# Key panels of the memory in split form, through the ring of weight panels

### What is the reference?

```python
m = rms_norm(mem, mem_norm_w[layer])                       # 256 rows x 1024
mkv = jnp.einsum('bmd,de->bme', m, w_mem_kv[layer])        # 1024 x 1024 weights
mk, mv = jnp.split(mkv, 2, axis=-1)                        # 4 key panels, 4 value panels
```

### Which lines change?

The key panels become panels 0 to 3 of the ring and the value panels 4 to 7; all later panels move up by four. ScalarE makes the high parts of the key panels between its work on the memory's norm and on x. VectorE makes the low parts of key panels 0 and 3, GpSimd those of 1 and 2. TensorE multiplies each key panel in 24 split matmuls, from the split memory that was already made for the value panels. The key panels 2 and 3 are loaded ahead of x. The value panels load behind x, each once the low part of the key panel in its slot is made, and the small constants behind them. The four buffers of the key panels are gone.

```diff
--- before.py
+++ after.py
@@ -28,7 +28,7 @@
 
 
 MEMS = 8
-V_P, IN_P, WOUT_P, UP1_P = 0, 4, 52, 68
+K_P, V_P, IN_P, WOUT_P, UP1_P = 0, 4, 8, 56, 72
 DOWN1_P = UP1_P + UP
 MIX_P = DOWN1_P + 24
 OUT2_P = MIX_P + 56 + 12
@@ -215,6 +215,8 @@
         out[MEM_O + i] = n
         if i >= 4:
             panel[V_P + i - 4] = n + (i % 2 == 0)
+        else:
+            panel[K_P + i] = n
     for i in range(48):
         n += 1
         out[IN_O + i] = panel[IN_P + i] = n
@@ -325,8 +327,6 @@
         f = at("f", ar + 4096, [P, HEADS, ROWS])
         tot = at("tot", ar + 6144, [P, HEADS, ROWS])
         memg = at("memg", ar, [P, KT, ROWS])
-        memk = at("memk", ar + 8192, [P, 3, 1024])
-        memk3 = at("memk3", ar + 21504, [P, 1024])
         memgh = at("memgh", ar + 2048, [P, KT, ROWS], f32r)
         memgl = at("memgl", ar + 4096, [P, KT, ROWS], f32r)
         mixh = at("mixh", ar, [P, 16, ROWS], f32r)
@@ -518,7 +518,6 @@
         mg_high = sem("mg_high")
         mg_low = sem("mg_low")
         raw_ready = [sem(f"raw_ready{i}") for i in range(RING)]
-        mem_weights = [sem(f"mem_weights{i}") for i in range(4)]
         mem_high = sem("mem_high")
         mem_low = sem("mem_low")
         clock_tile = sem("clock_tile")
@@ -577,10 +576,6 @@
 
             return 8 + WEIGHED[n] + [kk in tiles for tiles in TILES[n]].index(True) + 1
 
-        def mem_panel(i):
-
-            return memk[:, i, :] if i < 3 else memk3[:]
-
         def hcol(w):
             return slice(LEN - w, LEN)
 
@@ -599,17 +594,26 @@
         @block.sync
         def _(sp):
             sp.dma_start(vec[:, 0:VECS], a["vec"]).then_inc(vec_in, 16)
-            sp.dma_start(memx[:, 0:2, :], a["mem"][:, 0:2, :]).then_inc(mem_in[0], 16)
-            sp.dma_start(mem_panel(0), a["mem_panels"][0]).then_inc(mem_weights[0], 16)
+            def weights(p):
+
+                sp.dma_start(raw[:, p % RING, :], a["panels"][p]).then_inc(raw_ready[p % RING], 16)
+
+            def memory(j):
+
+                sp.dma_start(memx[:, 2 * j:2 * j + 2, :], a["mem"][:, 2 * j:2 * j + 2, :]).then_inc(mem_in[j], 16)
+
+            memory(0)
+            weights(K_P)
             for j in range(1, 4):
-                sp.dma_start(memx[:, 2 * j:2 * j + 2, :], a["mem"][:, 2 * j:2 * j + 2, :]).then_inc(mem_in[j], 16)
-            sp.dma_start(mem_panel(1), a["mem_panels"][1]).then_inc(mem_weights[1], 16)
+                memory(j)
+            weights(K_P + 1)
             sp.dma_start(ones[:], a["ones"]).then_inc(ones_in, 16)
+            weights(K_P + 2)
+            weights(K_P + 3)
             sp.dma_start(h[:, :, META:LEN], a["x"]).then_inc(x_in, 16)
-            sp.dma_start(mem_panel(2), a["mem_panels"][2]).then_inc(mem_weights[2], 16)
-            sp.dma_start(mem_panel(3), a["mem_panels"][3]).then_inc(mem_weights[3], 16)
             for r in range(RING):
-                sp.dma_start(raw[:, r, :], a["panels"][r]).then_inc(raw_ready[r], 16)
+                sp.wait_ge(lo_ready, K_P + r + 1)
+                weights(V_P + r)
             for name, dst in (("wglr", wglr[:]), ("upw", upw[:]), ("wba", wba[:]), ("masks", masks[:]), ("ident", ident[:]),
                               ("tri", tri[:]), ("lvl", lvl[:]), ("eye17", eye17[:]), ("fmat", fmat[:]), ("sel", sel[:]), ("meta", h[:, :, 0:META])):
                 sp.dma_start(dst, a[name]).then_inc(more_in, 16)
@@ -632,7 +636,7 @@
                         sp.wait_ge(lo_ready, g * 12 + (first + n - RING + 1))
                         sp.dma_start(raw[:, r, 0:size], a["down"][row][:, lo:lo + size]).then_inc(raw_ready[r], 16)
 
-            panels(RING, DOWN1_P, RING)
+            panels(IN_P, DOWN1_P, IN_P)
             down(0, DOWN1_P)
             panels(MIX_P, DOWN2_P, MIX_P - 24)
             down(1, DOWN2_P)
@@ -675,6 +679,9 @@
                 split[0] += count
 
             nc.gpsimd.memset(lnt[:, 0:ROWS], 1.0).then_inc(clock_tile, 1)
+            skip(K_P)
+            ahead(K_P + 2 - LEAD)
+            skip(K_P + 3)
             ahead(V_P)
             skip(IN_P)
             ahead(IN_P)
@@ -816,7 +823,11 @@
                 if kk % 2 == 0:
                     act.wait_ge(mem_in[kk // 2], 16)
                 A(memg[:, kk, :], memx[:, kk, :], ACT.Identity, scale=vcol("mem_norm", kk)).then_inc(mem_gained, 1)
+                if kk == 1:
+                    ahead(K_P - LEAD)
+            ahead(K_P + 1 - LEAD)
             squares(0)
+            ahead(K_P + 3 - LEAD)
             act.wait_ge(x_in, 16)
             squares(1)
             ahead(V_P - LEAD + 1)
@@ -1198,9 +1209,12 @@
                 CP(memgh[:, two, :], memg[:, two, :]).then_inc(mem_high, 1)
                 dve.wait_ge(mem_high, j + 1)
                 TT(memgl[:, two, :], memg[:, two, :], memgh[:, two, :].bitcast(f32), ALU.subtract).then_inc(mem_low, 1)
+                if j == 0:
+                    low_panel(K_P)
 
             dve.wait_ge(vec_in, 16)
             add_squares(0)
+            low_panel(K_P + 3)
             lb = vec[:, VEC_AT["lb"]:VEC_AT["lb"] + 4]
 
             TT(lb_m, lb, lb, ALU.subtract).then_inc(lb_shifted, 1)
@@ -1914,20 +1928,14 @@
 
             def mem_output(i):
 
-                o = MEM_O + i
-                pe.wait_ge(mem_weights[i], 16)
-                if o >= 4:
-                    pe.wait_ge(bank_free[o % 4], o // 4)
-                for kk in range(KT):
-                    if i == 0:
-                        pe.wait_ge(mem_gained, kk + 1)
-                    ins = M(pb[o % 4][:, 0:ROWS], mem_panel(i)[:, P * kk:P * kk + P], memg[:, kk, :],
-                            start=kk == 0, stop=kk == KT - 1)
-                ins.then_inc(passed, 1)
+                o, p = MEM_O + i, K_P + i
+                open_output(o, p)
+                products(pb[o % 4], p % RING, [(kk, kk) for kk in range(KT)], memgh, memgl, 0, ROWS, True, True,
+                         lambda kk: pe.wait_ge(mem_low, kk // 2 + 1)).then_inc(passed, 1)
 
             def mem_rows(i):
 
-                r = V_P + i - 4
+                r = (V_P + i - 4) % RING
                 pe.wait_ge(mem_low, 4)
                 pe.wait_ge(lo_ready, V_P + i - 4 + 2)
                 for rt in range(2):
@@ -2441,7 +2449,7 @@
     w_out = pack(x["w_out"], 16).reshape(8, P, 2, 1024)
     w_out = np.stack([w_out[i, :, half] for i, half in W_OUT])
     mem_panels = pack(x["w_mem_kv"], KT)
-    panels = np.concatenate([mem_panels[4:]] + [pack(p, KT) for p in (hf, gk, gq, hq, xq, gate, gv, hi)]
+    panels = np.concatenate([mem_panels] + [pack(p, KT) for p in (hf, gk, gq, hq, xq, gate, gv, hi)]
                             + [w_out, up(x["ffn1_wi_2"]), np.stack(mixer), pack(x["w_out_2"], KT), up(x["ffn2_wi_2"])])
     down = np.concatenate([pack(x["ffn1_wo_2"], FT), pack(x["ffn2_wo_2"], FT)])
 
@@ -2456,7 +2464,7 @@
              "dconv": columns(x["dn_conv_w_2"], 12), "dn_norm": columns(x["dn_norm_2"], 1),
              "a_log": np.broadcast_to(x["dn_A_log_2"].reshape(1, 8), (P, 8)),
              "dt_bias": np.broadcast_to(x["dn_dt_bias_2"].reshape(1, 8), (P, 8))}
-    arrays = {"panels": panels, "mem_panels": mem_panels[:4], "down": down, "x": rows(x["x"]), "mem": rows(x["mem"]), "meta": rows(x["meta_tokens_2"]),
+    arrays = {"panels": panels, "down": down, "x": rows(x["x"]), "mem": rows(x["mem"]), "meta": rows(x["meta_tokens_2"]),
               "vec": np.concatenate([table[n] for n in VEC_AT], 1), "upw": np.concatenate([x["gla_w_gate_up"]] * 2),
               "wglr": glr.reshape(KT, P, 16).transpose(1, 0, 2), "wba": ba.reshape(KT, P, 16).transpose(1, 0, 2),
               **constants()}
```

### What did one profiled run look like?

How to read it: one execution, slowest core, us unless ns; L and a number is a source line. 1 busy time by engine, 2 the same in 40 slices (tenths; PEclk the granted TensorE clock), 3 DMA queues, 4 the chain that set the end, 5 groups by cost and what they waited for, 6 DMA issues and landing times.

```text
span 1004.9 us, 21464 instructions
## 1 busy us (share of the span) xinstructions
PE 982.8 (98%) x8087; PEld 966.3 (96%) x8087; DVE 554.2 (55%) x984; ACT 488.1 (49%) x759; POOL 749.3 (75%) x586
## 2 busy tenths in 40 slices
PE   9999999999999999999999989999999999999996
PEld 7999999999999999999999889999999999999996
DVE  4946994457644444601874873466657574445103
ACT  6634334356564444444566834443264664444541
POOL 2896666657999888999389745667449549999993
PEclk9999999999999999999999989999999999999998
DMA  8564334443555555565454232343326736655661
GB/s 302 188 203 133 113 123 142 127 127 107 185 182 187 172 176 168 158 187 183 128 170 145 85 105 85 127 148 106 87 84 188 238 110 198 191 195 177 186 178 56
DMA packets 48346, 154.50 MB, mean 154 GB/s; under 512 B 6060, under 2 KB 11188, under 8 KB 48280
## 3 DMA queue, kind: packets, MB, share of 16 engines
q1 hardware_dynamic: 46128, 151.20, 48.5%
q10 hardware_dynamic: 2152, 2.38, 0.7%
HBM read 151.46 MB, written 2.10 MB: 153 GB/s over the span
## 4 chain that ended last, share of the span: by engine, by line
PE 82%; DVE 11%; ACT 3%; POOL 1%; issue 1%; DMA 1%; SPq 0%; DVEq 0%; ACTq 0%
PE panel L1830 67%; PE panel L1888 3%; POOL wlo L655 1%; DMA memk<-in_mem_panels 1%; PE aux L2256 1%; PE aux L2267 1%; DVE s L1330 1%; PE panel L1924 1%; PE aux L2229 1%; PE aux L2297 1%; PE aux L2306 1%; DVE tmp L1128 1%; DVE tmp L1228 1%; DVE k L1269 1%; DVE h L1134 1%
## 5 line engine op out<-in xcount | busy, mean ns | idle before, releaser
L655 POOL TENSOR_TENSOR wlo<-raw,whi 128x512 fp32r<-128x512 f32 x546 | 724.4, 1356 | 233.4 <-ACT whi L752 205.7
L1830 PE MATMUL panel<-xh,whi 128*128 128x256 f32 (+2 forms) x1440 | 415.9, 289 | 2.0 <-DVE xl L1117 1.3
L1830 PE MATMUL panel<-xh,wlo 128*128 128x256 f32 (+2 forms) x1440 | 409.3, 284 | 0.0
L1830 PE MATMUL panel<-xl,whi 128*128 128x256 f32 (+2 forms) x1440 | 409.1, 284 | 0.0
L752 ACT ACTIVATE whi<-raw 128x1024 fp32r<-128x1024 f32 x280 | 294.1, 1054 | 200.9 <-PE panel L1830 169.5
L1830 PEld LDWEIGHTS panel<-xh,whi 128*128 128x128 f32 x1440 | 272.8, 189 | 4.2 <-DVE xl L1117 1.6
L1830 PEld LDWEIGHTS panel<-xh,wlo 128*128 128x128 f32 x1440 | 272.9, 190 | 0.0
L1830 PEld LDWEIGHTS panel<-xl,whi 128*128 128x128 f32 x1440 | 272.2, 189 | 0.1
L1830 PE MATMUL panel<-hh,wlo 128*128 128x272 f32 (+1 forms) x352 | 100.5, 286 | 0.0
L1830 PE MATMUL panel<-hh,whi 128*128 128x272 f32 (+1 forms) x352 | 100.2, 285 | 0.0
L1830 PE MATMUL panel<-hl,whi 128*128 128x272 f32 (+1 forms) x352 | 99.9, 284 | 0.0
(11 more groups left out here) (357 smaller groups left out, 1570.2 us busy)
## 6 DMA issues: line engine op xcount, KB each, us to landing
raw<-in_panels SPq DMA_DIRECT2D x232, 512.0 KB, 3.5
raw<-in_down SPq DMA_DIRECT2D x32, 448.0 KB, 3.3
raw<-in_down SPq DMA_DIRECT2D x16, 512.0 KB, 3.6
memk<-in_mem_panels SPq DMA_DIRECT2D x4, 512.0 KB, 7.8
memx<-in_mem SPq DMA_DIRECT2D x4, 256.0 KB, 5.8
h<-in_x SPq DMA_DIRECT2D x1, 1024.0 KB, 8.8
spill<-h ACTq DMA_DIRECT2D x1, 1024.0 KB, 5.9
h<-spill ACTq DMA_DIRECT2D x1, 1024.0 KB, 7.2
```

Of the source, the lines that this page charges most:

```text
L655: ins = nc.gpsimd.tensor_tensor(wlo[:, slot, half], raw[:, slot, half], whi[:, slot, half].bitcast(f32), ALU.subtract)
L1830: ins = M(bank[:, 0:w], wt[:, slot, P * t:P * t + P], x[:, kk, c0:c0 + w], start=first and m == 0 and n == 0, stop=last and m == len(pairs ...
```

### What were the times without the change?

| what | value |
|---|---|
| time, median of 3 | 1006.2 us (1006.05 to 1006.91) |
| the profiled execution | 1006.72 us, span 1004.9 us |
| PE busy | 982.8 us (98%) |
| POOL busy | 749.3 us (75%) |
| DVE busy | 554.2 us (55%) |
| ACT busy | 488.1 us (49%) |
| HBM read | 151.46 MB, 153 GB/s over the span |

### What did the forecast say?

The prediction took the start to be bounded by when the input projection can run at full rate, through key panels, root and scaling of x; 1006.2 + 2.1 = 1008.3 us, range 1006.0 to 1010.2.

### What happened to the run time?

New time over old: 1.0067, so slower.

The changed kernel takes 1013.1 us (median of 4 runs, 1012.61 to 1014.5) against 1006.56 us (1006.05 to 1007.15) of the kernel before in the same measurement: ratio 1.0067, 95% interval 1.005 to 1.0084. It is slower by 6.5 us. The profiled execution took 1012.61 us with a span of 1010.8 us, 5.9 us longer than the span before.

The account below looks back on a forecast made before the run.

Parts of the forecast that it names:

- the scaling of x: VectorE's scaling of x, behind ScalarE's root: forecast to start at 26.7 us against 24.50 before, 2.2 us later.
- the end of the fourth key panel: TensorE's end of key panel 3: 18.1 + 2.9 + 0.8 (a norm sum) + 2.9 = 24.7 us.
- VectorE's and GpSimd's work behind the start of the scaling: VectorE's low part of the first projection panel and GpSimd's chain: forecast to move by 2.2 us, with TensorE following.
- x landed: Load of x: forecast to land near 16.2 us instead of 13.65, as a panel lands every 1.27 us.
- ScalarE's order of high parts and squares: ScalarE: memory squared until 14.5, panels 2 and 3 until 16.6, x squared until 19.1, then value panel 0.
- The low part of key panel 2: GpSimd makes it from 15.5 to 18.1 us, so TensorE starts that panel at 18.1 instead of 14.96.
- the 2.6 in the sum: GpSimd's time for one panel's low part: 10.52/4, 2.6 us, with value panels 0 and 1 done by 25.4.
- The shorter split products: TensorE's key panels: 2.9 us each against 3.72, 3.3 us back over four; reaching the projection, 1002.9 us; faster 0.12.

### Why was the prediction wrong?

**The main cause.** The change moved VectorE's seven adds for the norm of x into the time in which GpSimd makes low parts (the parts of the weights below their rounded high parts). All but the first then waited for a GpSimd instruction: 8.94 us in place of 3.17. TensorE's order has x's norm sum ahead of the products of the value panels (the value rows), so it stood still from 26 to 29.1 us, and the value rows began at 29.8 us in place of 23.7. With the same elements added in three wide instructions the kernel took 1010.06 us in place of 1013.1; with GpSimd held back during the adds they took 3.17 us again. Beside GpSimd a 256 column add of 0.42 us took 1.40 and one of 512 columns 1.65 in place of 0.69. The Trainium skill, page "SBUF — State Buffer", section "SBUF: two separate sides", says of VectorE's and GpSimd's shared port pair that it is an exclusive lock for the whole instruction, taken by a VectorE instruction with two SBUF inputs only against a GpSimd instruction that reads SBUF, and that the other side fully blocks. The 1.0 us on top at both widths agrees with a wait for each instruction. For its length the measurement decides: an add (0.42 us) and a half panel (1.27 us) one after the other would be 1.69 us, and the adds followed each other every 1.43 us, so about 0.26 us of the two overlapped.

**The step that failed.** The prediction let the scaling of x follow the end of the fourth key panel, put at 24.7 us, let TensorE follow the scaling, and gave the adds of x no term. At their speed in the kernel before they would have been done by then (20.2 plus 3.2 is 23.4 us). They ended at 29.12. So the scaling started at 31.44 and not at 26.7, against 24.50 before, and TensorE was held by the adds directly, through the norm sum and the value rows, not through the scaling. It was a missing term of 5.8 us (8.94 less 3.17), of which 4.4 us lay behind the bound of 24.7. The seven adds for the memory's norm had none either: they took 6.87 us in place of 3.17 and stand ahead of those of x. Where the memory's sum was made in wide instructions and GpSimd had no key panels, the sum of x began at 18.81 in place of 20.17.

**A second step, hidden behind the first.** The prediction moved VectorE's and GpSimd's work behind the start of the scaling by the same 2.2 us as that start. With wide adds for x the start came as forecast: in the profiled execution, whose clock was low on the first key panel and not on the second, the fourth key panel ended at 24.74 and the scaling began at 26.73. Yet the time was 1010.06 us. The scaling met more of GpSimd (7.50 us in place of 6.52), so the low part of the first projection panel, 32.68 in the kernel before, began at 35.89, 3.2 us later and not 2.2. The value rows began 3.2 us later too, at 26.9, when the second value panel's low part was ready; no run tells these two apart.

**The way to the measured time.** Behind the fourth key panel, the value rows start when the later of two things is done: the sum of x's squares, with the norm sum behind it, or the low part of the second value panel (us, profiled executions; the time is the median):

| kernel | sum made | low part ready | value rows start | time |
|---|---|---|---|---|
| before | 18.4 | 23.6 | 23.7 | 1006.56 |
| changed | 29.1 | 26.0 | 29.8 | 1013.1 |
| changed, twelve small matmuls in the wait | 28.9 | 25.8 | 29.4 | 1011.68 |
| changed, three wide adds for x | 24.4 | 26.8 | 26.9 | 1010.06 |
| changed, GpSimd held until the sum | 23.2 | 28.3 | 28.4 | 1013.35 |
| three wide adds for both norms, VectorE makes all key low parts | 23.2 | 25.5 | 25.6 | 1008.66 |

The earlier the value rows start, the shorter the time, but for the kernel with GpSimd held: it started them 1.4 us earlier than the changed one, lost 0.5 us of that to a low granted clock (0.75 from 30 to 34 us), and its median gained nothing.

The forecast was 1008.3 us, the kernel took 1013.1, 4.8 us more. Wide adds took away 3.0 us of it. Keeping GpSimd off the key panels, with the memory's sum in wide instructions too, took away another 1.4 us and left 1008.66: the value rows start 1.3 us earlier, and the scaling meets less of GpSimd (6.38 us in place of 7.50). In that kernel the scaling starts at 26.58 us, 2.1 us later than the 24.50 of the kernel before, and the time is 2.06 us above that of the kernel before beside it. The forecast had 2.2 and 2.1 us for these two, but that they agree is in part luck: there the landing of the last value panel (24.68) held the scaling, not the end of the fourth key panel, and GpSimd made no key panel.

**What held.** x landed at 16.00 (forecast 16.2). ScalarE's order of high parts and squares ran as laid out: its first value panel began at 18.46 (forecast 19.1). The low part of key panel 2 was there at 17.84 us (forecast 18.1), though TensorE came to that panel only at 19.1 and ended the fourth at 25.8 (forecast 24.7), since key panel 1 ran at a granted clock of 0.56. GpSimd took 2.9 us for a panel in place of the 2.6 in the sum and had value panels 0 and 1 done at 26.0 (forecast 25.4), since it waits for VectorE as well. The shorter split products gave nothing that shows at the end, as forecast: TensorE waited for low parts in between.

**The clock.** The standstill had a price of its own that the sum did not have. After the standstill to 29.1 us the granted clock was 0.63 until 33 us. With twelve small matmuls in the wait, the norm sum and the value rows together took 12.2 us in place of 13.3, and the time was 1011.68 us. That is a part of the cost of the slow adds: with wide adds the clock stayed at 1.00 there.

**The chance.** The prediction gave 0.50 to slower, and its range ended at 1010.2 us. The direction was right, but most of the 6.5 us came by the adds, which the prediction did not have. The range had no room for an engine slowed by a neighbour, although the scaling of x in the trace before, 6.52 us for eight instructions beside GpSimd, already showed one (it took 3.26 us in the changed kernel, where GpSimd was done).

### What carries over to other kernels?

When work moves in time, look at what runs on the neighbour engine in its new place: a chain of short VectorE instructions with two SBUF inputs pays one GpSimd instruction's remainder for each link (here 1.0 us on 0.42). So its length beside GpSimd is read from a place where it meets GpSimd, not from one where it is alone. If such a chain has to stand beside GpSimd, make it of few wide instructions. Holding GpSimd back frees the chain but delays whatever waits for GpSimd: here the value rows then waited until 28.4 us for its low parts, and no time was gained. And a saving on the busiest engine (3.3 us of products here) is worth nothing in a stretch in which that engine waits for what the change puts ahead of it.

### What did the runs show of the hardware that was not expected?

- The wait is by instruction and goes both ways. GpSimd's half panel took 1.27 us where VectorE had no such instruction, and about 1.47 us between VectorE's adds of 256 columns, one every 1.43 us. The one that started 0.09 us behind VectorE's add of 1024 columns (1.22 us) took 2.27 us.
- Not every VectorE instruction waits. The four that scale the keys out of PSUM, with one SBUF input, took 0.41 us each (1.41 us together) from 29.03 on with GpSimd at work, no more than an add of that width took without GpSimd (0.42 us).
- After TensorE's standstill from 26.0 to 29.1 us the granted clock was 0.63 from 29.1 to 33.0 us; in the kernel with twelve small matmuls there it was 1.00 from 22 to 100 us. The length of a standstill alone did not tell what the clock would do: behind 1.58 us of waiting for key panel 1 in the changed kernel it was 0.50 (16 to 18 us), behind 1.71 us of waiting for the value rows in the kernel with wide adds it stayed at 1.00.
